# Where the products that rotate the window queries stand: all eight ahead of the recurrence, none between its levels

## Chip, cores and metric

One NeuronCore of a Trainium2 chip. The metric is the device time of one launch in microseconds (us), lower is better. The whole step is one program on that core: TensorE (PE), VectorE (DVE), ScalarE (ACT), GpSimd (POOL) and the DMA queue of SyncE (SP) run side by side and wait for each other by semaphores.

## What is computed

One decoder layer for a prompt of 512 tokens and for 8 sample tokens (520 columns in all), in float32. What bears on the change are the two halves of the mixer:

```python
proj = h @ lp['w_in']
p_rwkv = proj[..., :RWKV_COLS]                  # 1792 columns: r, k, v, decay, rate, gate
p_swa = proj[..., RWKV_COLS:]                   # 768 columns: 512 of q, 128 of k, 128 of v
y_rwkv, new_shift, new_wkv = rwkv7_time_mix(p_rwkv, shift_prev, wkv0, lp)   # a recurrence over the tokens
q = rope(p_swa[..., :SWA_WIDTH].reshape(B, T, SWA_HEADS, SWA_HEAD), pos)    # rotation of the queries
k = rope(p_swa[..., SWA_WIDTH:SWA_WIDTH + KV_WIDTH].reshape(B, T, SWA_KV_HEADS, SWA_HEAD), pos)
# rope: x1, x2 = halves of a head; [x1 * cos - x2 * sin, x2 * cos + x1 * sin]
y_swa = swa_banded(q, k, v, lp['attn_sink'])    # window of 128 tokens
y = jnp.concatenate([y_rwkv, y_swa], axis=-1) @ lp['w_out']
```

After the mixer come cross attention, a mixture of 32 experts (top 2) and the final norm.

## The kernel before

The program goes through stages in a fixed order: the rows of x are normalised and turned; the combined projection, 20 blocks of 128 columns (`project`, key `("proj", j, s)`, s the half of 260 of the 520 columns), with the preparation of the recurrence beside it (`FRONT_ORDER`, line 57); the recurrence with the window attention (`RECUR_ORDER`, line 68); the norm of its heads, the output projection, cross attention and the experts.

**The recurrence.** The 512 tokens are four tiles (t = 0 to 3) of two chunks of 64. Each tile takes: `tok` (turn three operands by token), `AB` (products of the chunk, two halves), `N0` (a first 64 by 64 matrix for each head), six `level` steps that invert a triangular matrix by repeated products (key XM adds to the inverse, MM and NN square the factors), and `fin` (keys akv, G and WT). The state itself moves on with `U` and `S`, and `Y` gives the outputs. From tile 1 on, the `U`, `S` and `Y` of the tile before stand between the steps of the tile. A level works on two groups of four heads; each product of a group is eight 64 by 64 matmuls into one bank of PSUM, which DVE (XM, line 2047; odd NN, line 2051) or ACT (MM and even NN, line 1692) takes out.

**The rotation of the queries.** SQ[:, c, :] holds queries (c = 0 to 3, written by the blocks 14 to 17 of the projection). A step `("rq", c, s)` is one matmul on PE, `sel[:, 0, :]` (a permutation) by 260 columns of SQ, and three operations on DVE:

```python
elif what == "rq":
    o = filled(dve, ("rq", t, n))
    tt(ropeT, o[:, 0:HALF], sinT[:, hs], ALU.mult).then_inc(evac["v"], 1)      # L2000
    link(tt(SQ[:, t, hs], SQ[:, t, hs], cosT[:, hs], ALU.mult))                # L2001
    done(dve, ("rq", t, n))
    link(tt(SQ[:, t, hs], SQ[:, t, hs], ropeT, ALU.add))                       # L2003
```

`link` makes DVE wait until the operation has ended. L2000 reads a bank and one table; L2001 and L2003 read two operands in SBUF. The rotated queries are first read by the window scores `("ws", 0, 0)` in tile 3, after its level 4. In the kernel before, the eight `rq` steps stand behind the levels 2, 3, 4 and 5 of tile 1 and of tile 2.

**What sets the order.** `RECUR_ORDER` is a list written by hand. PE, DVE and ACT each go through the same list and run their part of each step, so a step's place in it is its place on every engine; each engine works strictly in that order. `bank_plan` (line 111) goes through the list too: each product gets the next of 8 banks, and PE may write a bank once the product eight places before has been taken out (`reuse`, line 510). `filled` makes DVE or ACT wait until PE has closed a product, `done` until a product has been taken out.

**Around the start of the recurrence.** The last blocks of the projection are `("last", 0)` and `("last", 1)` (blocks 18 and 19, in halves). Behind them PE comes to AB of tile 0, which DVE takes out (L2025, four of 128x512, times a mask); N0 follows (L2031, two), then the start of the inverse (L2039, two operations with both inputs in SBUF). POOL scales two operands by chunk after each half of block 19 (L781 and L782), and from there on works on the state of the sample tokens (L798 to L812, each line eight operations of 128x256); its first part waits for rows that came back from HBM (vec_d). DVE reduces those products for it in the steps `sample`. The masks and the tables sinT and cosT are in SBUF long before.

Of the kernel before, what the change touches and what calls it, by code (L numbers as in the profile page):

```python
# [64 lines left out]

RECUR_ORDER = [("AB", 0, 0), ("AB", 0, 1), ("N0", 0, 0), ("level", 0, 0), ("level", 0, 1)] + \
              [("level", 0, k) for k in range(2, 6)] + [("fin", 0, 0), ("sample", 0, 0)]
for _t in range(1, TILES):  # L70
    RECUR_ORDER += [("tok", _t, 0), ("U", _t - 1, 0)] + \
        [("AB", _t, 0), ("S", _t - 1, 0), ("AB", _t, 1), ("U", _t - 1, 1), ("N0", _t, 0), ("level", _t, 0),
         ("S", _t - 1, 1), ("level", _t, 1), ("Y", _t - 1, 0)] + [("sample", 0, 1)] * (_t == 2)
    if _t < TILES - 1:
        RECUR_ORDER += [("level", _t, 2), ("rq", 2 * _t - 2, 0), ("level", _t, 3), ("rq", 2 * _t - 2, 1),
                        ("level", _t, 4), ("rq", 2 * _t - 1, 0), ("level", _t, 5), ("rq", 2 * _t - 1, 1)]
    else:
        RECUR_ORDER += [("rk", 0, 0), ("level", _t, 2), ("rk", 0, 1), ("rk", 1, 0), ("level", _t, 3), ("rk", 1, 1),
                        ("vk", 0, 0), ("level", _t, 4), ("ws", 0, 0), ("level", _t, 5)]
    RECUR_ORDER += [("fin", _t, 0)]  # L80
RECUR_ORDER += [("ws", 1, 0), ("U", 3, 0), ("wp", 0, 0), ("S", 3, 0), ("ws", 2, 0), ("U", 3, 1), ("wp", 1, 0),
                ("S", 3, 1), ("ws", 3, 0), ("Y", 3, 0), ("wp", 2, 0), ("wp", 3, 0)]
# [28 lines left out]
def bank_plan():  # L111
# [5 lines left out]
    for what, n in FRONT_ORDER:  # L117
# [12 lines left out]
        elif what == "turn":  # L130
# [3 lines left out]
            g += [(("tok", 0, i), "a") for i in range(3)]  # L134
    for what, t, n in RECUR_ORDER:
        if what == "level":
# [2280 lines left out]
```

## Time and profile before

| | us |
|---|---|
| three runs | 850.98, 844.87, 852.36 |
| median | 850.98 |
| the profiled execution, its own time | 848.17 |
| its span, first to last instruction | 846.0 |

The profiled execution lies 2.8 us under the median, and 2.2 us of its time lie around the span. Busy, as shares of the span: PE 84%, its weight loads (PEld) 64%, DVE 44%, ACT 25%, POOL 11%. The mean granted clock of TensorE is 0.889 of full speed. The recurrence lies from about 218 to 375 us of the span. Times in rows are us from the start of the span; a duration is the time of one instruction or of a merged run of them, and `x4` is how many were merged. "idle before" is how long the engine had stood still, and the arrow names what it waited for.

### The profile page before, as it was taken

Reading aid. Unit: us, or ns where it says so; the run is one execution under the profiler, and the core shown is the slowest. Engines: PE = TensorE matmul, PEld = TensorE weight load, DVE = VectorE, ACT = ScalarE, POOL = GpSimd, SP = SyncE. Lnnn points to the kernel's source line nnn. Section 1 sums busy time; section 2 is a strip of 40 time slices with the busy share of each in tenths; the row PEclk is TensorE's granted clock in tenths of the full one; section 3 lists DMA queues with packets and bytes.
Section 4 is the critical chain, followed back from the end, with each engine's and each line's share of the span. In section 5 each row is a group of like instructions: output and inputs, shape, how many; then the busy total and the mean of one; then the engine's idle time right before and its main releaser. Section 6 shows DMA issues by size and latency. Waiting matters only on the chain.

```text
span 846.0 us, 16080 instructions
## 1 busy us (share of the span) xinstructions
PE 707.3 (84%) x6972; PEld 537.5 (64%) x6972; DVE 368.9 (44%) x717; ACT 214.9 (25%) x538; POOL 92.3 (11%) x122
## 2 busy tenths in 40 slices
PE   4999999999879889567979989858798249999943
PEld 3874887878878878556844458645347247777721
DVE  4210139992365674645682230463143632222217
ACT  4250114334222212434501011331121002222214
POOL 0100000000864000000000000000000013443210
PEclk9999999999999999859989989975896559999966
DMA  9622240002101000410507020032539448999826
GB/s 316 232 100 99 100 148 1 1 1 58 60 3 54 4 3 4 138 22 2 206 1 298 1 100 0 26 100 74 182 125 398 175 143 330 408 405 406 332 78 250
DMA packets 42491, 113.89 MB, mean 135 GB/s; under 512 B 10187, under 2 KB 12677, under 8 KB 41116
## 3 DMA queue, kind: packets, MB, share of 16 engines
q1 hardware_dynamic: 36964, 102.18, 32.7%
q0 software_dynamic: 4864, 8.53, 2.8%
q10 hardware_dynamic: 592, 2.13, 0.7%
q8 instruction: 56, 0.92, 0.4%
q14 instruction: 15, 0.12, 0.0%
HBM read 105.88 MB, written 16.24 MB: 144 GB/s over the span
## 4 chain that ended last, share of the span: by engine, by line
PE 72%; DVE 17%; ACT 4%; issue 3%; DMA 3%; SPq 0%; POOLq 0%; DVEq 0%
PE bank L868 52%; PE bank L1487 7%; PE bank L872 5%; PE bank L1501 4%; PE bank L1473 3%; DVE arena L1911 1%; PE bank L1495 1%; DMA arena<-in_norm_mix 1%; DMA arena<-pair_d 1%; DVE arena L2093 1%; DMA arena<-hn_d,arena 1%; DVE arena L2025 1%; DVE arena L2344 1%; DVE arena L2172 1%; ACT arena L1731 1%
## 5 line engine op out<-in xcount | busy, mean ns | idle before, releaser
L868 PE MATMUL bank<-arena 64*64 64x64 f32 (+12 forms) x5172 | 532.1, 297 | 61.8 <-DMA arena<-pair_d 11.4
L868 PEld LDWEIGHTS bank<-arena 64*64 64x64 f32 (+5 forms) x5172 | 399.0, 160 | 183.6 <-issue 94.2
L872 PE MATMUL bank<-arena 128*128 128x128 f32 (+4 forms) x392 | 57.5, 299 | 52.3 <-issue 16.7
L872 PEld LDWEIGHTS bank<-arena 128*128 128x128 f32 (+4 forms) x392 | 49.9, 166 | 67.5 <-issue 27.5
L1487 PEld LDWEIGHTS bank<-arena 128*64 128x64 f32 x1024 | 58.6, 138 | 19.8 <-issue 19.8
L824 POOL DMA_INDIRECT arena<-hn_d,arena x16 | 16.7, 1044 | 443.9 <-DVE arena L2297 420.1
L1487 PE MATMUL bank<-arena 128*64 128x128 f32 x1024 | 63.5, 277 | 0.0
L2304 DVE TENSOR_TENSOR arena<-bank,arena 128x512 f32<-128x512 f32 x32 | 22.1, 692 | 59.4 <-PE bank L1473 59.4
L1592 ACT COPY arena<-bank 128x260 f32<-128x260 f32 x40 | 15.0, 375 | 108.7 <-PE bank L868 108.7
L828 POOL DMA_INDIRECT pair_d<-arena x32 | 31.8, 993 | 61.1 <-ACT arena L1794 54.1
L2135 DVE TENSOR_TENSOR arena<-arena,bank 128x512 f32<-128x512 f32 x16 | 11.0, 687 | 61.4 <-PE bank L868 61.4
L1692 ACT COPY arena<-bank 128x256 f32<-128x256 f32 x56 | 20.8, 372 | 65.5 <-PE bank L868 64.4
L1501 PE MATMUL bank<-arena 128*64 128x512 f32 x128 | 35.4, 632 | 0.9 <-ACT arena L1790 0.9
L1731 ACT ACTIVATE arena<-arena 128x1024 f32<-128x1024 f32 (+1 forms) x10 | 10.6, 1057 | 97.4 <-DVE arena L2135 90.6
L1867 DVE COPY arena<-arena 128x9 f32<-128x9 f32 x14 | 2.4, 172 | 68.1 <-ACT arena L1592 67.9
L1473 PE MATMUL bank<-arena 128*128 128x128 f32 x128 | 23.4, 312 | 9.4 <-DMA arena<-hn_d,arena 9.4
L1794 ACT COPY arena<-bank 128x512 f32<-128x512 f32 x32 | 18.7, 585 | 46.2 <-PE bank L1501 46.2
L781 POOL TENSOR_TENSOR arena<-arena 128x256 f32<-128x256 f32 x8 | 5.0, 621 | 184.7 <-PE bank L868 184.7
L1473 PEld LDWEIGHTS bank<-arena 128*128 128x128 f32 x128 | 17.6, 197 | 11.5 <-issue 9.5
L2315 DVE TENSOR_TENSOR arena<-arena,bank 128x64 f32<-128x64 f32 x32 | 7.1, 221 | 40.6 <-ACT arena L1788 40.6
L2047 DVE TENSOR_TENSOR arena<-arena,bank 128x256 f32<-128x256 f32 x40 | 16.3, 420 | 12.3 <-PE bank L868 11.7
L2162 DVE TENSOR_REDUCE arena<-bank 128x2 f32<-128x512 f32 x8 | 5.5, 689 | 33.9 <-PE bank L868 33.8
(235 smaller groups left out, 545.8 us busy)
## 6 DMA issues: line engine op xcount, KB each, us to landing
arena<-in_w_exp_gate SPq DMA_DIRECT2D x32, 512.0 KB, 11.8
arena<-in_w_exp_up SPq DMA_DIRECT2D x32, 512.0 KB, 15.0
arena<-in_w_exp_down SPq DMA_DIRECT2D x32, 512.0 KB, 15.7
arena<-in_w_in SPq DMA_DIRECT2D x5, 2048.0 KB, 9.4
arena<-in_x_prompt SPq DMA_DIRECT2D x8, 512.0 KB, 6.1
arena<-in_w_out SPq DMA_DIRECT2D x2, 2048.0 KB, 11.0
arena<-in_cache_mem_k SPq DMA_DIRECT2D x8, 512.0 KB, 7.2
arena<-in_cache_mem_v SPq DMA_DIRECT2D x8, 512.0 KB, 3.8
```

The costliest lines, as they stand in the source:

```text
L824: pool.indirect_dma_start(dst, None, hn_d, bass.IndirectOffsetOnAxis(rows.bitcast(U32), 0), bounds_check=NT - 1, oob_is_err=False).then_in ...
L828: pool.indirect_dma_start(half_rows, bass.IndirectOffsetOnAxis(rows.bitcast(U32), 0), src, None, bounds_check=2 * PAIRS_E - 1, oob_is_err= ...
L868: last[0] = pe.matmul(out, lhsT, rhs, start=start, stop=stop, skip_group_check=True)
L872: last[0] = pe.transpose(out, in_, ident[0:n, 0:n])
L1473: ins = pe.transpose(bX[(2 * p + i) % 3][:, k * P:(k + 1) * P], xk[:, 4 * i + k, :], ident)
L1487: ins = pe.matmul(o[BS * g:BS * g + BS, 0:2 * BS].rearrange("p (a f) -> p a f", a=2), rows[:, k, :], w[:, 0:2, lo:lo + BS], start=k == 0, ...
L1501: ins = pe.matmul(bY[b % 2][BS * n:BS * n + BS, :], actT, wdn[b % NW][:, n * 512:(n + 1) * 512], start=True, stop=True, skip_group_check=True)
L1692: act.copy(dst[(n + 1) % 2][:, 4 * q:4 * q + 4, :], o[:, 0:256].rearrange("p (h t) -> p h t", h=4)).then_inc(evac["a"], 1)
L1731: link(act.activation(junk[0:R, :], x[0:R, t, :], ACT.Square, accum_out=ms))
L1794: act.copy(yb[b % NB3], bY[b % 2][:, :]).then_inc(s_ay, 1)
L2047: tt(Xi[:, qs, :], Xi[:, qs, :], o[:, 0:256].rearrange("p (h t) -> p h t", h=4), ALU.add) \
L2304: tt(xTe[p % 2][:, 4 * i:4 * i + 4, :], bX[n % 3][:, :].rearrange("p (k n) -> p k n", k=4), g, ALU.mult) \
```

## The change

The eight `rq` steps leave their places behind the levels of tiles 1 and 2 and stand at the head of `RECUR_ORDER`, in the same order among themselves. Nothing else is edited: the same instructions run, and the bank plan is made from the new list.

```diff
-RECUR_ORDER = [("AB", 0, 0), ("AB", 0, 1), ("N0", 0, 0), ("level", 0, 0), ("level", 0, 1)] + \
+RECUR_ORDER = [("rq", c, s) for c in range(4) for s in range(2)] + \
+              [("AB", 0, 0), ("AB", 0, 1), ("N0", 0, 0), ("level", 0, 0), ("level", 0, 1)] + \
               [("level", 0, k) for k in range(2, 6)] + [("fin", 0, 0), ("sample", 0, 0)]
 for _t in range(1, TILES):
     RECUR_ORDER += [("tok", _t, 0), ("U", _t - 1, 0)] + \
         [("AB", _t, 0), ("S", _t - 1, 0), ("AB", _t, 1), ("U", _t - 1, 1), ("N0", _t, 0), ("level", _t, 0),
          ("S", _t - 1, 1), ("level", _t, 1), ("Y", _t - 1, 0)] + [("sample", 0, 1)] * (_t == 2)
     if _t < TILES - 1:
-        RECUR_ORDER += [("level", _t, 2), ("rq", 2 * _t - 2, 0), ("level", _t, 3), ("rq", 2 * _t - 2, 1),
-                        ("level", _t, 4), ("rq", 2 * _t - 1, 0), ("level", _t, 5), ("rq", 2 * _t - 1, 1)]
+        RECUR_ORDER += [("level", _t, k) for k in range(2, 6)]
```

On PE, at the start of the recurrence (128x260 are products of the projection and, now, of the rotation; 64x128 are those of AB):

```order
 L872 MATMUL bank<-arena 128x128 x12
-L868 MATMUL bank<-arena 128x260 x32
+L868 MATMUL bank<-arena 128x260 x40
 L868 MATMUL bank<-arena 64x128 x32
 L868 MATMUL bank<-arena 64x64 x288
```

Eight matmuls of 260 columns now follow the last 32 of the projection, ahead of AB.

On PE in tile 1, from level 0 (in the first row) to akv (in the last of each side); 128x260 is a rotation, 128x1 closes a step of `Y`:

```order
 L868 MATMUL bank<-arena 64x64 x152
 L868 MATMUL bank<-arena 128x1
-L868 MATMUL bank<-arena 64x64 x64
-L868 MATMUL bank<-arena 128x260
-L868 MATMUL bank<-arena 64x64 x48
-L868 MATMUL bank<-arena 128x260
-L868 MATMUL bank<-arena 64x64 x32
-L868 MATMUL bank<-arena 128x260
-L868 MATMUL bank<-arena 64x64 x16
-L868 MATMUL bank<-arena 128x260
-L868 MATMUL bank<-arena 64x64 x48
+L868 MATMUL bank<-arena 64x64 x208
```

The four rotations are gone from between the levels; tile 2 reads the same.

On DVE before, at the start of the recurrence (L1947 and L1948 end the preparation, L2025 takes out AB, L2031 takes out N0):

```order
L1947 TENSOR_TENSOR arena<-arena 128x520 x4
L1948 MEMSET arena 128x256
L2025 TENSOR_TENSOR arena<-bank,arena 128x2x256 x4
L2031 TENSOR_TENSOR arena<-bank,arena 128x4x64 x2
L2039 TENSOR_TENSOR arena<-arena 128x256 x2
```

And on DVE in the changed kernel, the last of the eight rotations and what follows it:

```order
L2000 TENSOR_TENSOR arena<-bank,arena 128x260
L2001 TENSOR_TENSOR arena<-arena 128x260
L2003 TENSOR_TENSOR arena<-arena 128x260
L2025 TENSOR_TENSOR arena<-bank,arena 128x2x256 x4
L2031 TENSOR_TENSOR arena<-bank,arena 128x4x64 x2
```

The three rows L2000, L2001 and L2003 stand eight times between L1948 and the first L2025: 24 operations that AB's evacuation now comes behind.

## Rows read from the trace of the kernel before

**Rows 1.** The page: the chain that ended last, its shares by engine.
```profile
PE 72%; DVE 17%; ACT 4%; issue 3%; DMA 3%; SPq 0%; POOLq 0%; DVEq 0%
```
**Rows 2.** The chain in order of time into tile 0: start us, us, what.
```profile
203.84 15.14 PE bank L868 x96
...
222.25 5.76 PE bank L868 x190
```
**Rows 3.** Timeline of DVE at the start of tile 0: start us, us, line, operation.
```profile
219.04 2.48 DVE L2025 TENSOR_TENSOR arena<-bank,arena 128x512 f32<-128x512 f32 x4 [14.17 <-PE bank L868]
221.44 0.75 DVE L2031 TENSOR_TENSOR arena<-bank,arena 128x256 f32<-128x256 f32 x2
222.11 1.15 DVE L2039 TENSOR_TENSOR arena<-arena 128x256 f32<-128x256 f32 x2
```
**Rows 4.** Timeline of ACT: the last two halves of the projection taken out.
```profile
214.41 0.38 ACT L1592 COPY arena<-bank 128x260 f32<-128x260 f32 x1 [3.13 <-PE bank L868]
217.91 0.38 ACT L1592 COPY arena<-bank 128x260 f32<-128x260 f32 x1 [3.13 <-PE bank L868]
```
**Rows 5.** Timeline of DVE in tile 1: operations of two rotations, then a level's.
```profile
262.67 0.82 DVE L2001 TENSOR_TENSOR arena<-arena 128x260 f32<-128x260 f32 x1
...
268.55 0.43 DVE L2000 TENSOR_TENSOR arena<-bank,arena 128x260 f32<-128x260 f32 x1 [0.63 <-PE bank L868]
268.89 0.42 DVE L2001 TENSOR_TENSOR arena<-arena 128x260 f32<-128x260 f32 x1
269.35 0.43 DVE L2003 TENSOR_TENSOR arena<-arena 128x260 f32<-128x260 f32 x1
269.81 0.75 DVE L2047 TENSOR_TENSOR arena<-arena,bank 128x256 f32<-128x256 f32 x2
```
**Rows 6.** Timeline of POOL: from the end of the projection, and its last operation.
```profile
217.96 0.62 POOL L781 TENSOR_TENSOR arena<-arena 128x256 f32<-128x256 f32 x1 [2.24 <-PE bank L868]
...
223.53 5.54 POOL L798 TENSOR_TENSOR arena<-arena 128x256 f32<-128x256 f32 x8 [0.88 <-DMA arena<-vec_d]
229.03 5.55 POOL L800 TENSOR_TENSOR arena<-arena 128x256 f32<-128x256 f32 x8
...
262.47 0.73 POOL L812 TENSOR_TENSOR arena<-arena 128x256 f32<-128x256 f32 x1
```
**Rows 7.** Timelines: L2039 in tile 1, POOL at that time, L2039 in tile 2.
```profile
248.88 1.60 DVE L2039 TENSOR_TENSOR arena<-arena 128x256 f32<-128x256 f32 x2
...
247.06 5.38 POOL L806 TENSOR_TENSOR arena<-arena 128x256 f32<-128x256 f32 x7
...
282.31 0.75 DVE L2039 TENSOR_TENSOR arena<-arena 128x256 f32<-128x256 f32 x2
```
**Rows 8.** Timeline of DVE: XM of level 2's second group, and akv, tiles 0 and 1.
```profile
229.57 0.42 DVE L2047 TENSOR_TENSOR arena<-arena,bank 128x256 f32<-128x256 f32 x1 [1.50 <-PE bank L868]
...
237.31 0.69 DVE L2056 COPY arena<-bank 128x512 f32<-128x512 f32 x1 [0.51 <-PE bank L868]
...
260.76 0.42 DVE L2047 TENSOR_TENSOR arena<-arena,bank 128x256 f32<-128x256 f32 x1 [0.98 <-PE bank L868]
...
271.74 0.69 DVE L2056 COPY arena<-bank 128x512 f32<-128x512 f32 x1
```
**Rows 9.** Level 0 to akv, tiles 0 and 1: us; busy PE, PEld, DVE, ACT, POOL; PEclk; DMA share; GB/s.
```profile
222.25:237.31 15.06, 14.70 (x480) 14.29 (x480) 6.92 (x16) 5.21 (x14) 11.44 (x17) 1.00 0.20 76
249.02:271.74 22.72, 22.23 (x618) 20.31 (x618) 12.49 (x30) 5.87 (x16) 14.18 (x22) 0.93 0.13 49
```
**Rows 10.** The same columns: the start of tile 1, and the start of the experts.
```profile
248.00:252.00 4.00, 2.98 (x56) 2.98 (x58) 2.45 (x5) 0.85 (x3) 4.00 (x6) 0.61 0.00 0
252.00:256.00 4.00, 4.00 (x143) 4.00 (x143) 1.66 (x4) 1.13 (x4) 4.00 (x8) 0.96 0.02 4
...
688.00:692.00 4.00, 2.03 (x10) 2.06 (x11) 0.74 (x2) 0.00 (x0) 0.00 (x0) 0.50 0.69 257
692.00:696.00 4.00, 3.98 (x34) 3.60 (x34) 1.34 (x2) 0.00 (x0) 0.99 (x1) 0.50 0.35 88
```

## The prediction

> **What bounds the kernel now.** I read the page's chain first: 72% of the span hangs on TensorE and 17% on VectorE [rows 1], and none of it on GpSimd. So work that leaves PE can pay, and work put in front of PE costs. Then I read the chain in order of time around the change. PE runs through the projection without a break until the recurrence begins, and enters level 0 of tile 0 at 222.25 us [rows 2]. Between the two lies a short stretch of DVE. The timeline of DVE shows what it did before: it had stood idle for 14.17 us, took out AB and N0 from 219.04 on, and PE started level 0 when N0 was out [rows 2, 3]. The reader should see two things there: DVE is the engine on the path at exactly this place, and its idle time lies before the projection ends, not behind it. The table by stage shows the other place: from level 0 to akv PE is busy nearly throughout in both tiles (14.70 of 15.06 us, 22.23 of 22.72 us), and tile 1, which holds four rotations and also S and Y of tile 0, is longer [rows 9]. Between the levels the rotations take PE's time and, at the end, DVE's.
>
> **The change, part by part.**
>
> *What tiles 1 and 2 lose.* Tile 0 has the same levels without rotations, so it gives the price. From the XM of level 2's second group to the copy of akv, tile 0 takes 237.31 - 229.57 = 7.74 us and tile 1 takes 271.74 - 260.76 = 10.98 us [rows 8]. Nothing else differs between these two points, since S and Y stand before level 2. The gain is 3.24 us for a tile, 0.81 us for a rotation. Part is the matmul: one half block of the projection is eight matmuls of this shape, 217.91 - 214.41 = 3.50 us apart [rows 4], so one takes 0.44 us. The rest I don't resolve: PE's change between shapes, and at the end DVE, which goes from L2003 into L2056 without a wait. Tile 2 has the same four steps: 2 x 3.24 = **6.5 us gained**. What is late next in those tiles is PE itself with the levels' own products, as in tile 0, so I expect the full amount; the bound below is the matmuls alone, 8 x 0.44 = 3.5 us.
>
> *What the start of tile 0 gains in work, PE's side.* Eight matmuls, 8 x 0.44 = 3.5 us, behind the last block, whose evacuation starts at 217.91 [rows 4]. They would end at about 221.4. The banks they write were emptied by ACT by then. This is covered by what DVE does meanwhile, so I count nothing for PE.
>
> *DVE's side.* DVE can't start a rotation before PE has closed it: 217.9 + 0.44, so about 218.35, at the very time at which it began AB before (219.04). Its 14.17 idle us are over by then and hide nothing. It works in order, so AB of tile 0 waits behind all 24 operations, N0 behind AB, and level 0 behind N0. An undisturbed rotation took 269.81 - 268.55 = 1.26 us of DVE in tile 1 [rows 5]: 8 x 1.26 = 10.1 us. That is the low bound.
>
> *The neighbour.* At the old place POOL was nearly always done; at the new one it isn't. POOL starts L781 and L782 at 217.96 and then runs L798 and L800 until 234.6, with a gap of 0.88 us [rows 6]. L2001 and L2003 have both inputs in SBUF, as have POOL's operations. The one L2001 that met POOL took 0.82 us instead of 0.42: it started at 262.67, while POOL's last L812 ran from 262.47 to 263.20 [rows 5, 6]. The pair L2039, also with two inputs in SBUF, took 1.60 us beside POOL and 0.75 us without it in tile 2 [rows 7], and 1.15 us in tile 0, where POOL stopped at 222.65, during the pair [rows 3, 6]. So one such operation gains about 0.40 us and a pair up to 0.85. A rotation has two of them: 1.26 + 0.85 = 2.11 us at most by these rows. L2000 reads a bank, and POOL can use that time, so I take 2.0 us: 8 x 2.0 = 16.0 us. POOL has 24 operations to give, about 15.7 us of its own and longer when it waits in turn, so it is there to the end of the block.
>
> The Trainium skill bears on this (SBUF — State Buffer, SBUF: two separate sides): the pair of ports that VectorE and GpSimd share is an exclusive lock, held for a whole instruction, and an operation of DVE with two SBUF inputs takes it against one of GpSimd that reads SBUF. The rows agree in kind: the 0.82 us end just after POOL's operation has ended. By the rule each of L2001 and L2003 could wait for a whole operation of POOL; what that would give is the third rival below.
>
> *The start of level 0.* DVE ends the block at 218.35 + 16.0 = 234.35 us. There it starts what it started at 219.04: **15.3 us late**. AB's evacuation is no faster for having its banks full earlier, since DVE was the slower one there already (four in 2.48 us without a gap [rows 3]). By the low bound the delay is 218.35 + 10.1 - 219.04 = 9.4 us, by the highest reading 218.35 + 16.9 - 219.04 = 16.2.
>
> *The clock.* PE may write N0's second bank once the sixth rotation's L2000 is done, at 218.35 + 5 x 2.0 + 0.35 = 228.7 us. So it has done AB and N0 by about 229, with long waits, and then stands until level 0 at 234.35 + (222.25 - 219.04) = 237.6 us. Before, tile 0's levels ran at a granted clock of 1.00 [rows 9]. Tile 1 began after a wait of PE and ran at 0.61 in its first 4 us and 0.96 in the next [rows 10], which is 3.4 us at half clock (1.2 instead of 2.4 GHz), worth 1.7 us while PE is busy. At the start of the experts, after a longer wait, PE worked at half clock from about 690 to at least 696 us [rows 10], worth 3.0 us. Tile 0 will now start like one of these. I take **2.0 us**, with 1.7 and 3.0 as bounds; nothing at all only if PE doesn't stand idle, and it must.
>
> *What else moves.* No DMA is issued by a rotation, and no queue is passed: SP and POOL have the same rows in the same order. Rotated queries are ready far before the first window scores. POOL finishes a few us later, and its results are wanted by DVE only after fin of tile 0, which itself comes 15 us later. Behind the recurrence each load of SP waits for a step that is on the chain, so the delay isn't absorbed by transfers that run ahead.
>
> *Sum.* + 15.3 + 2.0 - 6.5 = + 10.8 us. On the profiled execution's own time: 848.17 + 10.8 = **859.0 us**. Against the median of the runs, which is 2.8 us higher, it would be 861.8.
>
> **The rivals.**
>
> *Second: POOL hardly disturbs.* If DVE's operations mostly win, the block is 10.1 us and the delay 9.4. The sum is 9.4 + 2.0 - 6.5 = + 4.9, so 853.1 us. For it: there is one case only of an L2001 that met POOL. Against it: POOL has its next operation ready at once throughout [rows 6], and L2039, which met it in two tiles, was slow in both [rows 3, 7].
>
> *Third: each waits for a whole operation of POOL.* POOL's operations are 0.58 us apart, so a rotation is 0.35 + 2 x (0.58 + 0.42) = 2.35 us, the block 18.8 and the delay 18.1. With the long cold start of 3.0: + 14.6, so 862.8 us. Against it: the pair in rows 7 took 1.60 us, not 2.0.
>
> *Fourth, the other side: not slower, by the clock of tiles 1 to 3.* The wait of PE before level 0 is what costs tiles 1 to 3 a stretch of 3.4 us at half clock each. Tiles that are 3.2 us shorter put these waits at other moments. If all three kept the full clock (the rows show tile 1, and I assume the same of 2 and 3), 3 x 1.7 = 5.1 us come back; with an undisturbed block and a tile 0 that stays at full clock as well, it is 9.4 - 6.5 - 5.1 = - 2.2, so 846 us. It decides only if the block costs less than 11.6 us. For it: tile 0 kept the full clock, though PE waits for N0's evacuation before it too. Against it: the steps that make these waits stay as they are, I have no row by which their moments decide, and PE's new wait is far longer.
>
> That the change doesn't do what it says can be left out: the order of the instructions shows it on both engines.
>
> **How the numbers follow.** Chances: forecast 0.62, second 0.25, third 0.10, fourth 0.03. The forecast's own range is 856 to 862. For 8 in 10 the low end must reach to the second rival, 852 (853.1 less a microsecond of scatter), and the high end to 865, which takes in the third and a median that lies above the profiled execution. About 1% is what a measurement of this kernel can tell from no change, here 8.5 us. The third rival and 0.53 of the forecast's 0.62 lie beyond it: slower 0.63. The rest of the forecast, the second and most of the fourth lie within: same 0.35. Faster by over 1% is left with 0.02.
>
> **What would show it.** In the profile of the changed kernel: L2000 first at about 218.3; 24 operations of DVE without a gap of waiting for PE; L2001 and L2003 at 0.7 to 0.9 us (right), at 0.42 (second rival); the first L2025 at about 234.3 and level 0 at about 237.6; PE's clock at 0.5 there and back within 3 to 6 us; XM of level 2's second group to akv about 7.7 us in tiles 1 and 2 as in tile 0. From fin of tile 3 on everything should lie some 11 us later and take as long as before. The prediction is wrong if AB is taken out before 226, if the gain of a tile is under 2 us, or if the stages behind the recurrence take up the delay.

## The result, and the profile after

The changed kernel takes 858.82 us in the median of 14 runs (854.79 to 860.84), the kernel before 848.15 in 14 runs beside them (844.87 to 852.98). The ratio is 1.0116, with a 95% interval of 1.0093 to 1.0138: slower by 1.2%, some 9.8 us; the two medians themselves lie 10.7 us apart. The forecast was 859.0 us, + 10.8. The sum came out; the terms behind it did so only in part, and their errors cancelled, which was luck.

The profiled execution has a span of 858.6 us. The chain's shares by engine, on its page, show PE's share down by two points and DVE's up by one [rows 1]:

```profile
PE 70%; DVE 18%; ACT 4%; DMA 3%; issue 3%; POOL 1%; SPq 0%; POOLq 0%; DVEq 0%
```

The timelines of ACT and DVE at the start of tile 0 (start us, us, line, operation) answer to [rows 3, 4]. The projection's last copy comes at 219.70 here, 1.79 us later than before, which I don't count to the change: the kernel before had it anywhere from 217.66 to 219.95 in four profiles.

```profile
219.70 0.38 ACT L1592 COPY arena<-bank 128x260 f32<-128x260 f32 x1 [3.13 <-PE bank L868]
```

```profile
220.21 0.43 DVE L2000 TENSOR_TENSOR arena<-bank,arena 128x260 f32<-128x260 f32 x1 [13.54 <-PE bank L868]
220.55 0.68 DVE L2001 TENSOR_TENSOR arena<-arena 128x260 f32<-128x260 f32 x1
221.26 0.73 DVE L2003 TENSOR_TENSOR arena<-arena 128x260 f32<-128x260 f32 x1
222.03 0.43 DVE L2000 TENSOR_TENSOR arena<-bank,arena 128x260 f32<-128x260 f32 x1
222.37 0.42 DVE L2001 TENSOR_TENSOR arena<-arena 128x260 f32<-128x260 f32 x1
222.82 0.73 DVE L2003 TENSOR_TENSOR arena<-arena 128x260 f32<-128x260 f32 x1
...
232.07 0.43 DVE L2000 TENSOR_TENSOR arena<-bank,arena 128x260 f32<-128x260 f32 x1
232.41 0.49 DVE L2001 TENSOR_TENSOR arena<-arena 128x260 f32<-128x260 f32 x1
232.94 0.84 DVE L2003 TENSOR_TENSOR arena<-arena 128x260 f32<-128x260 f32 x1
233.81 2.48 DVE L2025 TENSOR_TENSOR arena<-bank,arena 128x512 f32<-128x512 f32 x4
236.21 0.74 DVE L2031 TENSOR_TENSOR arena<-bank,arena 128x256 f32<-128x256 f32 x2
```

Read the last column first: DVE had stood idle for 13.54 us, and then nothing more: 24 operations without a wait for PE, and AB only behind them. The block took 233.81 - 220.21 = 13.60 us. AB was taken out 14.11 us behind the projection's last copy (233.81 - 219.70) instead of 1.13 us: 12.98 us late.

POOL in the same time, by its timeline, answers to [rows 6]:

```profile
219.74 0.62 POOL L781 TENSOR_TENSOR arena<-arena 128x256 f32<-128x256 f32 x1 [2.24 <-PE bank L868]
220.32 0.62 POOL L782 TENSOR_TENSOR arena<-arena 128x256 f32<-128x256 f32 x1
220.90 0.81 POOL L781 TENSOR_TENSOR arena<-arena 128x256 f32<-128x256 f32 x1
221.67 0.80 POOL L782 TENSOR_TENSOR arena<-arena 128x256 f32<-128x256 f32 x1
...
225.56 7.06 POOL L798 TENSOR_TENSOR arena<-arena 128x256 f32<-128x256 f32 x8
```

From the third on, POOL's operations start 0.77 to 0.79 us apart instead of 0.58, and the eight of L798 take 7.06 us instead of 5.54. Two of them fall into each rotation. The two engines take turns, and both pay.

PE, by its timeline, waits twice and then stands until level 0:

```profile
225.72 1.10 PE L868 MATMUL bank<-arena 64*64 64x128 f32 x32 [1.52 <-POOL arena L782]
229.15 1.13 PE L868 MATMUL bank<-arena 64*64 64x64 f32 x32 [2.32 <-DVE arena L2000]
237.01 5.16 PE L868 MATMUL bank<-arena 64*64 64x64 f32 x100 [6.73 <-DVE arena L2031]
```

The first row shows how a releaser can be misread. It names POOL, but the code lets the second half of AB into its banks when the fourth rotation's L2000 is done, and that L2000 ran from 225.15 to 225.58. A POOL operation (L782) happened to end at 225.60; POOL's part for tile 0 was over long before.

The table by stage (us; busy PE, PEld, DVE, ACT, POOL; PEclk; DMA share; GB/s) for N0 to akv of tiles 0, 1 and 2, and for akv of tile 3 to the last window scores:

```profile
236.21:253.53 17.32, 16.46 (x480) 16.19 (x480) 7.95 (x20) 5.21 (x14) 2.64 (x4) 0.85 0.02 4
264.42:286.02 21.60, 19.52 (x610) 18.89 (x610) 8.58 (x19) 5.86 (x16) 15.00 (x23) 0.92 0.13 52
295.92:315.18 19.26, 18.03 (x610) 17.50 (x610) 12.03 (x21) 5.87 (x16) 0.00 (x0) 1.00 0.02 5
354.12:397.48 43.36, 28.59 (x277) 24.46 (x278) 20.07 (x35) 16.50 (x62) 0.00 (x0) 0.65 0.28 78
```

And the same four stages of the kernel before, in its fourth profile (span 848.6 us), taken for the experiments:

```profile
223.48:240.44 16.96, 16.11 (x480) 15.84 (x480) 7.72 (x19) 5.21 (x14) 12.23 (x19) 0.90 0.20 69
251.34:274.72 23.38, 22.09 (x618) 20.18 (x618) 13.45 (x31) 5.87 (x16) 15.00 (x23) 0.93 0.12 48
284.62:308.14 23.52, 22.21 (x618) 20.30 (x618) 16.45 (x33) 5.87 (x16) 0.00 (x0) 0.93 0.02 5
347.08:387.83 40.75, 25.98 (x277) 22.16 (x278) 20.08 (x35) 16.45 (x62) 0.00 (x0) 0.66 0.30 83
```

The other stages of the recurrence are equal within 0.1 us. Against this profile the changed kernel's span is made up so (us): AB late 12.98; tile 0 + 0.36; tile 1 - 1.78; tile 2 - 4.26; the stage behind tile 3 + 2.61. That is + 9.9, and with the projection's end 0.25 earlier + 9.7, of 858.6 - 848.6 = 10.0; the remaining 0.3 us lie behind the window scores. Against the first profile, on which the forecast stood, three of the terms are other: tile 0 + 1.45, tile 1 - 1.93, tile 2 - 4.25.

### The profile page after: what moved, and what is told of

Same layout as the page of the kernel before. It is cut to its first block, busy times and chain, and to the rows that moved or that the text cites. A ratio compares the mean times of both kernels' runs of the same rounds, so it can differ in the third digit from the quotient of the medians.

```text
span 858.6 us, 16080 instructions
## 1 busy us (share of the span) xinstructions
PE 715.0 (83%) x6972; PEld 544.4 (63%) x6972; DVE 372.9 (43%) x717; ACT 215.2 (25%) x538; POOL 95.8 (11%) x122
## 3 DMA queue, kind: packets, MB, share of 16 engines
q10 hardware_dynamic: 592, 2.13, 0.6%
## 4 chain that ended last, share of the span: by engine, by line
PE 70%; DVE 18%; ACT 4%; DMA 3%; issue 3%; POOL 1%; SPq 0%; POOLq 0%; DVEq 0%
PE bank L868 52%; PE bank L1487 7%; PE bank L872 5%; PE bank L1501 4%; PE bank L1473 2%; DVE arena L1911 1%; PE bank L1495 1%; ACT arena L1660 1%; DMA arena<-hn_d,arena 1%; DMA arena<-in_norm_mix 1%; DMA arena<-pair_d 1%; DVE arena L2093 1%; DVE arena L1956 1%; DVE arena L2025 1%; ACT arena L1677 1%
## 5 line engine op out<-in xcount | busy, mean ns | idle before, releaser
L868 PE MATMUL bank<-arena 64*64 64x64 f32 (+12 forms) x5172 | 539.0, 300 | 68.7 <-DVE arena L2031 14.1
L868 PEld LDWEIGHTS bank<-arena 64*64 64x64 f32 (+5 forms) x5172 | 405.0, 163 | 190.2 <-issue 95.0
L872 PE MATMUL bank<-arena 128*128 128x128 f32 (+4 forms) x392 | 59.9, 307 | 49.4 <-issue 16.6
L1501 PE MATMUL bank<-arena 128*64 128x512 f32 x128 | 34.5, 618 | 0.9 <-ACT arena L1790 0.9
L1794 ACT COPY arena<-bank 128x512 f32<-128x512 f32 x32 | 18.8, 586 | 45.3 <-PE bank L1501 45.3
L781 POOL TENSOR_TENSOR arena<-arena 128x256 f32<-128x256 f32 x8 | 5.6, 699 | 187.0 <-PE bank L868 187.0
L1473 PEld LDWEIGHTS bank<-arena 128*128 128x128 f32 x128 | 17.6, 197 | 12.7 <-issue 10.7
## 6 DMA issues: line engine op xcount, KB each, us to landing
arena<-in_w_out SPq DMA_DIRECT2D x2, 2048.0 KB, 10.8
```

Of the source, the lines that this page charges most:

```text
L868: last[0] = pe.matmul(out, lhsT, rhs, start=start, stop=stop, skip_group_check=True)
L872: last[0] = pe.transpose(out, in_, ident[0:n, 0:n])
L1473: ins = pe.transpose(bX[(2 * p + i) % 3][:, k * P:(k + 1) * P], xk[:, 4 * i + k, :], ident)
L1501: ins = pe.matmul(bY[b % 2][BS * n:BS * n + BS, :], actT, wdn[b % NW][:, n * 512:(n + 1) * 512], start=True, stop=True, skip_group_check=True)
L1794: act.copy(yb[b % NB3], bY[b % 2][:, :]).then_inc(s_ay, 1)
```

## The experiments

All edits are to the changed kernel where nothing else is said.

**1. Without the rotations.** It leaves them out altogether, so the queries stay unrotated, and splits the cost from the gain.

```diff
-RECUR_ORDER = [("rq", c, s) for c in range(4) for s in range(2)] + \
-              [("AB", 0, 0), ...
+RECUR_ORDER = [("AB", 0, 0), ...
```

> Edit: the changed kernel with the eight rotations of the queries left out altogether, on PE and on DVE (the queries stay unrotated, so this part of the computation is missing). It measures the two terms apart: against the kernel before it is the gain of tiles 1 and 2 alone, against the changed kernel it is the cost of the block at the head alone. My theory (block on the path of DVE, gain 3.24 us for each of the two tiles): 6.5 us under the kernel before, so near 841.7 us, and 16 to 17 us under the changed kernel; first L2025 about 1.1 us behind the last copy of the projection, clock 1.00 in tile 0. Rival, only the matmuls' own time comes back in the tiles: 8 x 0.44 = 3.5 us under the kernel before. Rival, the block's cost is made elsewhere (more than the front of tile 0 is disturbed): less than 14 us under the changed kernel.

Measured: 845.21 us in the median, ratio to the kernel before 0.9953 (0.9929 to 0.9977), so 4.0 us under it, and the difference of the two ratios puts it 13.8 us under the changed kernel. Both numbers are smaller than expected, and by the median alone the rival of 3.5 us would do as well as the 6.5. The profiles decide between them. The tiles gave 5.94 us together, nearly what they should: N0 to akv 19.98 us in tile 1 and 21.12 in tile 2, 3.55 and 2.39 us under the first profile of the kernel before. But tile 0 took 0.37 more, and the stage behind tile 3 took 42.87 us, 2.13 more than in that profile. The 13.8 us bear out the block of 13.6 us on DVE and not the 16 to 17. They are not the same thing, though: between the two profiles AB is 14.11 - 1.13 = 12.98 us late, since the first rotation starts 0.51 us behind the projection's last copy and AB would start 1.13 us behind it, and the stages that follow add another 1.2 us.

**2. POOL held back until the block is over.**

```diff
                 if n % 4 == 0:
                     pool.wait_ge(full, place[("proj", 19, n // 4)] + 1)
+                if n == 4:
+                    pool.wait_ge(s_rqd, 1)
...
                     link(tt(SQ[:, t, hs], SQ[:, t, hs], ropeT, ALU.add))
+                    if (t, n) == (3, 1):
+                        dve.memset(small[:, 44:45], 0.0).then_inc(s_rqd, 1)
```

> Edit: the changed kernel, with POOL held before its fifth chunk (the second half of L781 and L782, and all of L798 and L800 behind it) until DVE has ended the last rotation. DVE and PE do the same work in the same order. In the changed kernel the block of 24 operations took 233.81 - 220.21 = 13.60 us, with L2003 at a median of 0.84 us. Theory, the two engines hinder each other where both inputs of DVE's operation lie in SBUF: L2003 0.43, L2001 0.42, the block 8 x 1.26 = 10.1 us, AB taken out 3.5 us earlier, the whole 3 to 3.5 us under the changed kernel, near 855.5 us. Rival, the long L2003 is DVE's own (its wait for the operation before, the buffer ropeT shared by all): block 13.6 us and the time unchanged at 858.8. Rival, POOL's later work now stands in the way of fin of tile 0 or of the pair L2039: some of the 3.5 us comes back as a wait of DVE for POOL.

Its timelines of DVE (the first rotation, the start of the second, and AB) and of POOL (its first operation behind the new wait):

```profile
220.27 0.43 DVE L2003 TENSOR_TENSOR arena<-bank,arena 128x260 f32<-128x260 f32 x1 [13.54 <-PE bank L871]
220.62 0.42 DVE L2004 TENSOR_TENSOR arena<-arena 128x260 f32<-128x260 f32 x1
221.07 0.43 DVE L2006 TENSOR_TENSOR arena<-arena 128x260 f32<-128x260 f32 x1
221.53 0.43 DVE L2003 TENSOR_TENSOR arena<-bank,arena 128x260 f32<-128x260 f32 x1
...
230.55 2.48 DVE L2030 TENSOR_TENSOR arena<-bank,arena 128x512 f32<-128x512 f32 x4
```

```profile
230.61 0.62 POOL L784 TENSOR_TENSOR arena<-arena 128x256 f32<-128x256 f32 x1 [13.04 <-DVE arena L2008]
```

(Lines are three to five further down in this kernel.) Nothing else was done to DVE's own work (a memset of 0.06 us behind the block gives the signal), and a rotation takes 1.26 us again; AB comes 230.55 - 219.76 = 10.79 us behind the projection's last copy instead of 14.11. The time is 855.66 us, ratio 1.0068 (1.0042 to 1.0095). The 3.3 us between the two are what POOL's neighbourhood cost, and the rival (a slow L2003 of DVE's own) falls. POOL's later work was nowhere waited for.

**3. PE kept at work during its wait.** The products of N0 of tile 0 were written five times over:

```diff
+                again = 5 if t == 0 else 1
+                for r in range(again):
...
-                        if c == 3:
+                            if c == 3 and r == again - 1:
                                 close()
```

> Edit: the changed kernel, with the sixteen products of N0 of tile 0 written five times over into the same banks before they are closed, so that PE works through most of its wait; results are the same. It asks for the clock's part. In the changed kernel PE stood still for 6.73 us before level 0 and ran at half clock from 227.9 to 241.5 us, 4.5 us of them in level 0, and level 0 to akv took 16.52 us against 15.06 before. Theory: with PE busy from 229.2 to about 234.5 the granted clock is back to 1.00 before or soon after level 0, that stretch takes 15.1 to 15.6 us, and the whole is 1 to 1.5 us under the changed kernel, near 857.6 us. Rival, the extra 1.5 us of tile 0 is not the clock but waits for banks or for POOL: the stretch stays at 16.5 us and the time at 858.8.

It took 858.09 us, ratio 1.0115 (1.0075 to 1.0156), as the changed kernel, and 16.85 us from N0 to akv of tile 0 instead of 17.32. It tells little, because the work was too short for the wait:

```profile
227.79 3.64 PE L868 MATMUL bank<-arena 64*64 64x64 f32 x160 [2.32 <-DVE arena L2002]
235.67 9.54 PE L868 MATMUL bank<-arena 64*64 64x64 f32 x266 [4.24 <-DVE arena L2033]
```

The clock fell to half at 228.9, while PE was at work in the five rounds (74 of the 160 matmuls began in the 1.1 us before, the other 86 took 2.5 us); PE had waited 1.52 and 2.32 us shortly before. Then it stood still for another 4.24 us, and the clock came back at 239.2, 3.5 us into level 0 instead of 4.5. The 16.85 us say little too: the changed kernel twice and experiments 5 and 6, whose tile 0 is the same, have 16.77 to 17.32. Whether full cover would hold the clock stays open.

**4. All eight behind block 17, before the turning by token.** The same steps, in the list of the projection:

```diff
-               ("proj", 11), ("proj", 16), ("proj", 17), ("turn", 0), ("last", 0), ("last", 1)]
+               ("proj", 11), ("proj", 16), ("proj", 17), ("rqs", 0), ("turn", 0), ("last", 0), ("last", 1)]
```

> Edit: the eight rotations ahead of the recurrence as in the changed kernel, but before the turning by token and the last two blocks of the projection (behind block 17), where DVE waited 9.8 us for PE at 192 to 202 us and then 14.2 us at 205 to 219 us in the kernel before. If the place on DVE's queue is what costs, and not being ahead of the recurrence, all of DVE's 8 x 1.26 = 10.1 us is covered and PE pays its 8 x 0.44 = 3.5 us: against the kernel before - 6.5 + 3.5 = - 3.0 us, near 845.1 us, 13.7 us under the changed kernel; L2001 and L2003 at 0.42 and 0.43 since POOL stands still there. Rival, any place ahead of the recurrence costs (banks, buffers, a late scaling of V): not under the kernel before.

It took 852.44 us, ratio 1.0036 (1.0007 to 1.0065): 6 to 7 us better than the changed kernel, but 3 us over the kernel before, as the rival has it, where 3 us under it were expected. Each rotation took 1.26 us there and AB came 1.13 us behind the projection's last copy, both as the theory has it. What it had left out is in PE's timeline:

```profile
204.23 0.60 PE L873 MATMUL bank<-arena 128*8 128x128 f32 x4 [0.66 <-DVE arena L1939]
205.49 0.60 PE L873 MATMUL bank<-arena 128*8 128x128 f32 x4 [0.66 <-DVE arena L1939]
206.75 0.66 PE L873 MATMUL bank<-arena 128*128 128x128 f32 x4 [0.66 <-DVE arena L1939]
208.01 4.37 PE L873 MATMUL bank<-arena 128*128 128x128 f32 x38 [0.60 <-DVE arena L1939]
```

Eight rotations fill all eight banks, and each of the next products waits until DVE has emptied one (L1939 is L2000 in this kernel). PE then moves at 1.26 us a step. From the end of the preparation to the projection's last copy it took 226.45 - 190.34 = 36.11 us instead of 217.91 - 189.49 = 28.42: 7.69 us. The matmuls are 3.5 of it, the four waits for a bank 2.6, and a wait of PE for ACT's copy of block 17 is 0.46; the last 1.1 us I don't resolve.

**5. The second step for the sample tokens moved within tile 2** (behind level 0).

```diff
-         ("S", _t - 1, 1), ("level", _t, 1), ("Y", _t - 1, 0)] + [("sample", 0, 1)] * (_t == 2)
+        [("sample", 0, 1)] * (_t == 2) + [("S", _t - 1, 1), ("level", _t, 1), ("Y", _t - 1, 0)]
```

> Edit: the changed kernel, with DVE's second step for the sample tokens (4.6 us of DVE) moved in tile 2 from behind Y of tile 1 to right behind level 0, where DVE waited 2.5 to 4 us for PE. In the changed kernel PE's chain in tile 2 ran through both operations of that step (2.21 and 2.29 us), while in the kernel before they cost nothing: tiles 1 and 2 took 23.53 and 23.51 us from N0 to akv. Theory: with the rotations gone this step of DVE is late next in tile 2, and this is why tile 2 gave back only 2.4 us without rotations where tile 1 gave 3.6; then from the second group of level 1 on tile 2 runs like tile 0, and N0 to akv takes 1 us less than 19.26 us at full clock, 18.2 to 18.5 (about 20 with a stretch at half clock in it). Rival: the rest of tile 2 is PE's own, the step is hidden, and the stretch stays at 19.2 to 19.3 us (21 with half clock).

The stretch stayed as it was, 19.34 us at full clock instead of 19.26 (the whole kernel took 856.76 us in its one run, which is within the scatter of the changed kernel's):

```profile
292.71:312.05 19.34, 18.16 (x610) 17.64 (x610) 11.88 (x22) 5.86 (x16) 0.00 (x0) 1.00 0.02 5
```

The two long operations are off PE's chain there, yet S and the first XM are taken out late in their place: XM comes 6.32 us behind N0 (299.03 - 292.71) instead of 4.33. The rival holds: taking the step from that place gains nothing measurable.

**6. The store of the sample tokens' state issued later.**

```diff
-            sp.dma_start(O["sample_wkv"][0].rearrange("b h (u i) j -> (b h u) (i j)", u=2), ...
             sp.wait_ge(s_ss, 9)
...
             sp.dma_start(ysr, ys_d).then_inc(s_ysl, 16)
+            sp.dma_start(O["sample_wkv"][0].rearrange("b h (u i) j -> (b h u) (i j)", u=2), ...
```

> Edit: the changed kernel, with the store of the sample tokens' state (1 MB) issued only behind Y of tile 2, not as soon as POOL has ended it. In the changed kernel PE stood still for 1.18 us at the last product of akv in tile 1, put down to issue, with the store issued 5 us before; in the kernel before the store was issued 8 us before the same product and PE did not stop. Theory: the store, now beside that product, delays what PE needs to go on (its instructions come by DMA): without it the stop is gone and tile 1 takes 20.4 us from N0 to akv, not 21.60. Rival: the stop is at this place of the program whatever moves beside it: it stays at 0.6 to 1.2 us.

The changed kernel's stop in tile 1, by PE's timeline:

```profile
285.77 0.21 PE L868 MATMUL bank<-arena 64*64 64x64 f32 x1 [1.18 <-issue]
```

With the late store there is no stop, PE goes on without a gap until it waits for the copy of akv (the row's 0.79 us), and the tile takes 20.17 us instead of 21.60:

```profile
269.78 13.68 PE L868 MATMUL bank<-arena 64*64 64x64 f32 x466
284.26 1.61 PE L868 MATMUL bank<-arena 64*64 64x64 f32 x64 [0.79 <-DVE arena L2056]
```

So the transfer beside it matters, as far as one profile shows it. That it is the fetch of PE's instructions which it delays is my reading and wasn't tested. The DMA packets of the trace go with it in time: the queue that carries instructions (q8) has packets at 277.6 and then only at 283.5 us, where the store's packets (280.3 to 283.5) end, and with the late store at 276.3 and 280.1. But in experiment 1 the same gap (260.7 to 266.8) lies beside the store and PE doesn't stop there. Nor did the kernel gain by it: tile 2 has a stretch at half clock again (294.8 to 298.2) and takes 20.85 us instead of 19.26, which is what tile 1 gave. The whole took 859.42 us in one run, within the scatter.

**7. The rotations spread over the end of the projection, two at a time**, and the same with the sample step moved as in experiment 5.

```diff
-               ("proj", 11), ("proj", 16), ("proj", 17), ("turn", 0), ("last", 0), ("last", 1)]
+               ("proj", 11), ("proj", 16), ("rqs", 0), ("proj", 17), ("rqs", 1), ("turn", 0), ("rqs", 2), ("last", 0), ("rqs", 3), ("last", 1)]
```

> Edit: the rotations ahead of the recurrence and spread over the end of the projection: c = 0 behind block 16, c = 1 behind block 17, c = 2 behind the turning by token, c = 3 between the two last steps of the projection. In the kernel with all eight behind block 17 PE waited four times for a bank that DVE had not taken out (2.6 us), and its turning ran at DVE's pace. Theory, position on DVE's queue and number of banks are what costs: with two at a time none of DVE's 10.1 us is on the path and PE pays 3.5 us for the matmuls; the gain of the tiles by the kernel without rotations is 4.0 us in the medians (5.9 in the profiles), so 0.5 to 2.4 us under the kernel before, near 847.5, and first L2025 1.1 us behind the last copy of the projection. Rival: being ahead of the recurrence costs by itself, as much as in the kernel with all behind block 17: 3 us over the kernel before.

> Edit: the spread rotations and the early sample step in one kernel, the candidate for a version under both. Theory: 0.5 to 2.4 us for the spread and 1.1 us for the sample step, so 1.6 to 3.5 us under the kernel before, near 846 us. Rival, the sample step was hidden: as the kernel with the spread rotations alone.

The first took 849.99 us, ratio 1.0022 (1.0001 to 1.0044), the second 848.82 us, ratio 1.0009 (0.9993 to 1.0025). The theory, 0.5 to 2.4 us under the kernel before, is ruled out by the interval of the first; the rival's 3 us over it lie within that interval (0.1 to 3.7), though in the median it is 1.6. The placement costs little now, but it gains nothing either. In the profile of the first, AB comes 1.13 us behind the last copy, and from the end of the preparation to that copy it takes 220.78 - 188.84 = 31.94 us, 3.52 more than before: eight matmuls take 3.50 [rows 4]. Against the first profile of the kernel before, tiles 1 and 2 give 4.03 and 2.64 us, tile 0 takes 1.64 more and the stage behind tile 3 takes 2.29 more (43.03 us). The sum is + 0.8 us, and with the end of the preparation 0.65 earlier + 0.1: both profiles have a span of 846.0 us. So what eats the gain lies not at the head but in tile 0 and behind tile 3, where PE ran longer at half clock. No version that does the whole computation was found to beat the kernel before.

**8. The kernel before three times more, and the changed one once more.** No edit.

> Edit: none, the kernel before once more, for its profile alone. In its first profile the stretch from akv of tile 3 (344.09) to the last scores of the window (384.83) took 40.74 us; in the changed kernel and in the four kernels derived from it, it took 42.9 to 43.4 us, with the same instructions, and the only difference on the chain is how long after PE's start at the second pT the half clock lasts (2.8 us against 9.4 us). Theory: which window of the clock that falls into differs from execution to execution, so this profile may show either 40.7 or about 43. Rival: the changed kernels cause the longer one, so this profile shows 40.7 again. Tile 0 at clock 1.00 from N0 to akv in 15.9 us, and akv of tile 1 at 23.5 us behind its N0, by both.

> Edit: none, a third profile of the kernel before. From akv of tile 3 to the last scores of the window its two profiles took 40.74 and 40.68 us, and the nine profiles of kernels without rotations between the levels 42.9 to 43.4 us. Theory, the missing rotations lead PE to the second pT at another moment of the clock's changes: 40.7 us again. Rival, it is chance from execution to execution: this one may well show 43.

> Edit: none, a fourth profile of the kernel before, for the same question. Theory: 40.7 us from akv of tile 3 to the last scores. Rival, chance: 43 in this one or in the third.

> Edit: none, the changed kernel once more. Theory: 43 us from akv of tile 3 to the last scores again, the block of rotations 13.6 us, tile 0 at half clock at its start and 17.3 us from N0 to akv, a stop of PE of about 1.2 us in tile 1. Rival, chance: 40.7 us in the first of these, and the others as they were.

| profile | N0 to akv, tile 0 | akv of tile 3 to the last scores |
|---|---|---|
| before, first | 15.87 | 40.74 |
| before, second | 17.04 | 40.68 |
| before, third | 17.06 | 43.31 |
| before, fourth | 16.96 | 40.75 |
| changed, first | 17.32 | 43.36 |
| changed, second | 17.29 | 43.37 |

Where the stage behind tile 3 is long, PE runs longer at half clock after its pause of 6.60 us. By PE's timelines, the same products (those behind the 16 transposes) in the third and in the fourth profile of the kernel before:

```profile
381.00 10.87 PE L868 MATMUL bank<-arena 128*64 128x128 f32 x178 [0.68 <-ACT arena L1677]
```

```profile
382.75 8.62 PE L868 MATMUL bank<-arena 128*64 128x128 f32 x178 [0.68 <-ACT arena L1677]
```

Three of four profiles of the kernel before are short here, 40.68 to 40.75 us; the third, with 43.31, is long like all ten of kernels without rotations between the levels (two of them the changed kernel), 42.87 to 43.37 us. Counted from akv of tile 3, the half clock ends 34.4 to 34.5 us on in the short ones and 40.0 to 41.0 us on in the long ones. So the same kernel can go either way from execution to execution, as the rival says. But it isn't chance alone: were the two sorts of kernels alike in this, eleven long profiles among fourteen would leave at most one to the four of the kernel before in about 1 of 90 cases. The 2.6 us went with the change in every profile; by which step it decides how the clock goes there is not shown.

## Why the prediction was right, and where it wasn't

**The mechanism at the head of tile 0** held in each step: no cover from DVE's earlier idle time, L2000 first as PE closed the first rotation, AB behind all 24 operations, PE covered, N0 held by the sixth rotation's bank, level 0 behind N0 without any further loss (2.4 us from L2025 to L2031, as before).

**The size of the block was too large**: 13.6 us, not 16.0, so the start is 13.0 us late and not 15.3. The term that was mis-sized is "one such operation gains about 0.40 us and a pair up to 0.85", used for both operations of a rotation. I read it off the pair L2039, in which nothing stands between the two. In a rotation L2000 leaves POOL alone, POOL runs an operation meanwhile, and by the time L2001 comes that one is nearly through: L2001 took 0.42 to 0.49 us in seven of eight cases (0.68 in the first). Only L2003, which comes right behind, waits: 0.73 us beside L781 and L782 and 0.84 beside L798. A rotation is two of POOL's turns, 0.77 + 0.79 = 1.56 us, and later 1.75. Experiment 2 shows that POOL is the cause; which of the two waits for the other is read from the two timelines. The Trainium skill's exclusive lock (SBUF — State Buffer, SBUF: two separate sides) names the operations that meet (two inputs in SBUF, against one of GpSimd that reads SBUF), and the trace agrees: L2000, which reads a bank, took 0.43 us all eight times, L2003 up to 0.84; but the third rival that I built on it, one full wait for each of the two, was further off (18.8 us) than the rows.

**The clock of tile 0** was there, 13.7 us at half clock of which 4.5 lie in level 0 and behind. It was hardly a new cost, though. Three of four profiles of the kernel before have a stretch of 3.4 us at half clock in tile 0, and take 17.0 us. The one profile I had showed me the exception. The term of 2.0 us is 1.45 us against that profile and 0.3 against the other three, no more than the scatter of 16.77 to 17.32 us in kernels with the same tile 0.

**The gain of tiles 1 and 2** was forecast at 6.5 us and is 6.0. It isn't 3.24 us for each tile. Tile 1 gave 1.8 us, because a stop of PE at the last product of akv took 1.2 us of it; tile 2 gave 4.3, of which the stretch at half clock that this tile no longer has is a part. The two go together: in the six of the ten profiles without rotations between the levels where PE stopped there for 0.83 to 1.45 us, tile 2 kept the full clock and took 19.26 to 19.64 us; in the four with 0.56 us or no stop, it had 3.4 us at half clock and took 20.75 to 21.12. So the sum moves little: 40.4 to 41.5 us for the two tiles, against 46.8 to 47.0 in the four profiles of the kernel before. Why the one goes with the other wasn't tested.

**The stage behind tile 3** was to "take as long as before". It took 2.6 us longer, a term that I had put at nothing. In the sum the errors are - 2.3 us for the block, - 1.6 for the clock of tile 0, + 0.5 for the gain and + 2.6 for this stage: - 0.8 of 10.8. Without that last one the kernel would have been some 7 us slower and not 10. That the forecast met the time is luck in this part.

**The second rival** (POOL hardly disturbs, 853.1 us) is what experiment 2 makes real: 855.7, and the 2.6 us over it are about what the stage behind tile 3 took longer. The fourth (not slower, by the clock of tiles 1 to 3) had one true piece: tile 2 kept its full clock. It was far from enough.

## What to carry to other kernels

Work that leaves a busy engine's stretch has to land where the other engine that serves it is idle: here the matmuls cost 0.44 us each anywhere, but their three DVE operations each cost little between the levels (a rotation gave back 0.7 to 0.8 us there, 0.44 of it the matmul) and 13.6 us in all at the head of a chain. Idle time counts by its position: DVE's 14 us of waiting stood before the data were there, not behind. And a burst as long as the ring of banks hands its consumer's pace to the producer; two at a time did not.

## What the runs showed of the hardware that was new to me

- DVE and POOL take turns, and both lengthen: POOL's L781 and L782 go from 0.58 to 0.77 us a piece, and L798 from 5.54 to 7.06 us for eight. A DVE operation that reads a bank costs neither: L2000 took 0.43 us each time, and in the kernel before POOL's operations stayed 0.58 us apart beside L2025.
- Beside a 1 MB store PE stopped for 0.56 to 1.45 us with no semaphore in sight ("issue" in the trace) in seven of the nine profiles that had the rotations out of the levels and the store at its place, within three matmuls of the same product; in the one profile with the store moved it didn't.
- Two executions of one and the same kernel differ in their stretches at half clock: among four profiles a stage in tile 0 differed by 1.2 us and a later one by 2.6 us. A term read from a single profile carries that much.
